# Silu as Exp and reciprocal in DeltaNet, and S5 passes emitted interleaved

**Profiler page.** The page is one execution under the profiler, slowest core; times in us unless marked ns, Lnnn a source line. Parts: engine busy times, 40 slices in busy tenths (PEclk is TensorE's granted clock), DMA queues, the critical chain, the costliest instruction groups (busy, mean ns, idle before and its releaser), DMA issues. The chain is left out here.

```text
span 12541.1 us, 142598 instructions; the slowest of 8 cores (12499.9 to 12541.1 us)
## 1 busy us (share of the span) xinstructions
PE 6983.9 (56%) x32288; PEld 3852.0 (31%) x32288; DVE 6451.3 (51%) x13303; ACT 4147.2 (33%) x9503; POOL 1726.9 (14%) x2267
## 2 busy tenths in 40 slices
PE   3757575679422212222497444544885757575788
PEld 1626253544100000000143212221343526262633
DVE  3444444453666666666445555555443544444444
ACT  4333333333223233323242222222324343434332
POOL 0101010100133343333200000000000101010100
PEclk7767676778655555555698666666886767676788
DMA  1000101012000000000131000100210000000022
GB/s 37 1 9 1 9 1 9 1 18 34 15 6 6 4 3 6 6 6 1 14 44 22 9 8 8 13 9 2 35 24 6 4 7 4 6 1 9 1 34 47
DMA packets 197897, 151.34 MB, mean 12 GB/s; under 512 B 113664, under 2 KB 164352, under 8 KB 197120
## 3 DMA queue, kind: packets, MB, share of 16 engines
q0 software_dynamic: 182576, 111.29, 7.6%
q1 hardware_dynamic: 14544, 30.93, 0.8%
HBM read 245.10 MB, written 8.39 MB: 20 GB/s over the span
## 5 line engine op out<-in xcount | busy, mean ns | idle before, releaser
L1207 PE MATMUL ps<-p_Ycs,p_Cp 128*128 128x512 bf16 x256 | 149.8, 585 | 2082.2 <-POOL p_Ysn L1201 2082.2
L285 DVE TENSOR_TENSOR sb_hT<-ps,sb_hT 128x512 f32<-128x512 f32 x1024 | 706.5, 691 | 1084.8 <-PE ps L281 976.7
L261 PE MATMUL ps<-sb_hn,p_w1b 128*128 128x512 bf16 x4096 | 927.9, 391 | 0.0
L281 PE MATMUL ps<-p_aT,p_w2b 128*128 128x512 bf16 x4096 | 915.2, 387 | 0.0
L774 ACT ACTIVATE p_Y<-ps 128x128 f32<-128x128 f32 x1536 | 402.4, 276 | 1057.3 <-PE ps L883 1000.8
L889 DVE TENSOR_TENSOR p_Rt<-ps,p_Rt 128x128 f32<-128x128 f32 x1536 | 424.7, 291 | 626.9 <-PE ps L887 585.9
L1207 PEld LDWEIGHTS ps<-p_Ycs,p_Cp 128*128 128x128 bf16 x256 | 26.6, 104 | 2306.8 <-issue 2306.8
L1173 ACT ACTIVATE p_sinT<-p_ang 128x512 f32<-128x512 f32 x256 | 161.1, 629 | 1705.2 <-DVE p_ang L1172 1705.1
L887 PE MATMUL ps<-p_Rt,p_X 128*128 128x128 f32 x3072 | 611.0, 327 | 46.1 <-DVE p_X L776 40.9
L268 ACT ACTIVATE p_rbuf<-ps 128x512 bf16<-128x512 f32 x512 | 305.7, 597 | 930.1 <-PE ps L261 928.8
L788 PE MATMUL ps<-sb_hn,p_wqkv 128*128 128x512 bf16 x1536 | 579.7, 551 | 36.6 <-ACT p_gsall L833 30.2
(11 more groups left out here) (326 smaller groups left out, 15399.5 us busy)
## 6 DMA issues: line engine op xcount, KB each, us to landing
p_w1b<-mlp_w POOLq DMA_DIRECT2D x32, 1024.0 KB, 17.0
p_w2b<-mlp_w POOLq DMA_DIRECT2D x32, 1024.0 KB, 10.8
p_wqkv<-gdn_w_in POOLq DMA_DIRECT2D x48, 256.0 KB, 6.2
sb_hT<-xT SPq DMA_DIRECT2D x4, 2048.0 KB, 19.8
p_Cf<-s_cpad SPq DMA_DIRECT2D x8, 1024.0 KB, 7.8
yT<-sb_hT SPq DMA_DIRECT2D x4, 2048.0 KB, 15.8
p_wgate<-gdn_w_in POOLq DMA_DIRECT2D x16, 256.0 KB, 8.2
p_wo<-gdn_w_out POOLq DMA_DIRECT2D x16, 256.0 KB, 7.1
```

What stands on the lines that cost most here:

```text
L261: fns = [lambda e, kc=kc, ps=ps, mc=mc, ts=ts: e.matmul(ps[:, :], lhsT=w1[:, kc, mc * 128:(mc + 1) * 128], rhs=hn[:, kc, ts], start=(kc == ...
L281: fns = [lambda e, mc=mc, ps=ps, dc=dc, ts=ts: e.matmul(ps[:, :], lhsT=w2[:, mc, dc * 128:(dc + 1) * 128], rhs=aT[:, mc, ts], start=(mc == ...
L285: S.op("dve", lambda e, ps=ps, dc=dc, ts=ts: e.tensor_tensor(out=hT[:, dc, ts], in0=ps[:, :], in1=hT[:, dc, ts], op=ALU.add), reads=[pt, ( ...
```

**Old kernel.**

- timed runs: 12633.36 and 12683.5 us, median 12658.43 us
- the profiled execution: 12542.62 us, span 12541.1 us
- busy: PE, DVE, ACT, POOL: 56%, 51%, 33%, 14%
- the stretch 3300 to 6900 us (S5): PE, DVE, ACT, POOL busy: 1237.92, 2164.82, 1081.43, 1115.13 us
- TensorE's granted clock there: 0.59 of full speed

**Reference program.**

```python
def gated_deltanet(h, ...):                     # layers 0 and 3
    qkv, gate, a_raw, b_raw = jnp.split(h @ w_in, [...], axis=-1)
    qkv = jax.nn.silu(causal_dwconv(qkv, conv_w))
    q = l2norm(q) * (GDN_DK ** -0.5);  k = l2norm(k)
    ...                                         # chunked delta rule -> o
    o = rmsnorm(o, o_norm_g) * jax.nn.silu(gate)
    return o @ w_out

def s5_mixer(h, ...):                           # layer 1: 64 groups of 64 complex states
    u = h @ w_in
    lam_bar = jnp.exp(lam * dt)
    bu = jnp.einsum('gpk,lbgk->lbgp', b_bar, ug)
    _, states = lax.associative_scan(combine, (a, bu), axis=0)
    y = jnp.real(jnp.einsum('gkp,lbgp->lbgk', c, states)) + d_skip * ug
    y = jax.nn.gelu(y)
    val, gt = jnp.split(y @ w_out, 2, axis=-1)
    return val * jax.nn.sigmoid(gt)
```

**Modification.** In the DeltaNet phase, each Silu becomes Exp of the negated input on ScalarE, then an add of 1, a reciprocal and a multiply on VectorE, with the tile `rstd` as scratch. In the S5 phase, a pass no longer emits its operations but collects them in two lists, `Tops` (angles, sine, cosine) and `Dops` (the rest); when all 32 passes of a block are collected, `Dops` of a pass is emitted alternating with `Tops` of the next one.

```diff
+                    sop("act", lambda e: e.activation(out=rsn[:, :], in_=acc[:, :], func=AF.Exp, scale=-1.0), reads=["acc"], writes=["rstd"])
+                    sop("dve", lambda e: e.tensor_scalar(out=rsn[:, :], in0=rsn[:, :], scalar1=1.0, scalar2=None, op0=ALU.add), reads=["rstd"], writes=["rstd"])
+                    sop("dve", lambda e: e.reciprocal(out=rsn[:, :], in_=rsn[:, :]), reads=["rstd"], writes=["rstd"])
                     if ch == 2:
-                        sop("act", lambda e, hsl=hsl: e.activation(out=fm[2][:, hsl], in_=acc[:, :], func=AF.Silu),
-                             reads=["acc"], writes=[("fm", 2, hf)])
+                        sop("dve", lambda e, hsl=hsl: e.tensor_tensor(out=fm[2][:, hsl], in0=acc[:, :], in1=rsn[:, :], op=ALU.mult),
+                             reads=["acc", "rstd"], writes=[("fm", 2, hf)])
                     else:
-                        sop("act", lambda e: e.activation(out=acc[:, :], in_=acc[:, :], func=AF.Silu), reads=["acc"], writes=["acc"])
+                        sop("dve", lambda e: e.tensor_tensor(out=acc[:, :], in0=acc[:, :], in1=rsn[:, :], op=ALU.mult), reads=["acc", "rstd"], writes=["acc"])
...
-                sop("act", lambda e, psg=psg, cq=cq: e.activation(out=gsall[:, 4 * cq:4 * cq + 4, :], in_=psg[:, :].rearrange("p (c v) -> p c v", v=128), func=AF.Silu),
-                    reads=[ptg], writes=["gsall"])
+                sop("act", lambda e, psg=psg: e.activation(out=rsn[:, :], in_=psg[:, :], func=AF.Exp, scale=-1.0), reads=[ptg], writes=["rstd"])
+                sop("dve", lambda e: e.tensor_scalar(out=rsn[:, :], in0=rsn[:, :], scalar1=1.0, scalar2=None, op0=ALU.add), reads=["rstd"], writes=["rstd"])
+                sop("dve", lambda e: e.reciprocal(out=rsn[:, :], in_=rsn[:, :]), reads=["rstd"], writes=["rstd"])
+                sop("dve", lambda e, psg=psg, cq=cq: e.tensor_tensor(out=gsall[:, 4 * cq:4 * cq + 4, :], in0=psg[:, :].rearrange("p (c v) -> p c v", v=128),
+                                                                    in1=rsn[:, :].rearrange("p (c v) -> p c v", v=128), op=ALU.mult),
+                    reads=[ptg, "rstd"], writes=["gsall"])
...
         def op(eng, fn, rd, wr):
-            S.op(eng, fn, reads=rd, writes=wr)
+            if cur["ops"] is None:
+                S.op(eng, fn, reads=rd, writes=wr)
+            else:
+                cur["ops"].append((eng, fn, list(rd), list(wr)))
...
+                    Tops, Dops = [], []
+                    cur["ops"] = Tops
                     op("act", ...)              # ang .. cosT_: angles, sine, cosine
...
+                    cur["ops"] = Dops
                     for q in range(1):          # Bp/Bs matmuls, kf, wv, scan, Ycs, Ysn, Cp/Cq matmuls
...
+                    cur["ops"] = None
+                    return Tops, Dops
...
+            emit(passes[0][0])
+            for n in range(len(passes)):
+                x, y = passes[n][1], (passes[n + 1][0] if n + 1 < len(passes) else [])
+                for k in range(max(len(x), len(y))):
+                    if k < len(x):
+                        emit([x[k]])
+                    if k < len(y):
+                        emit([y[k]])
```

More of the change, by code:

```diff
@@ L994, in dma @@
             S.op(eng, lambda e: e.dma_start(out=out, in_=in_), reads=list(reads), writes=[wtok], dsem=sem)
+        cur = {"ops": None}
         def op(eng, fn, rd, wr):
-            S.op(eng, fn, reads=rd, writes=wr)
+            if cur["ops"] is None:
+                S.op(eng, fn, reads=rd, writes=wr)
+            else:
+                cur["ops"].append((eng, fn, list(rd), list(wr)))
         HL = 512
@@ L1115, in mc_block @@
         def mc_block(mc):
+            passes = []
             dma("pool", wu[:, :, :], w_in[:, :, mc * 128:(mc + 1) * 128], "wu", "wu")
@@ L1182, in one_pass @@
                         pss, pts = self.PS.get()
[L1183 to L1186, removed]
+                        op("pe", lambda e, psz=psz, ts=ts: e.matmul(psz[:, :], lhsT=Bp[:, gl, :], rhs=ub[:, ts], start=True, stop=True),
+                           BP + UB, [ptz])
+                        op("pe", lambda e, pss=pss, ts=ts: e.matmul(pss[:, :], lhsT=Bs[:, gl, :], rhs=ub[:, ts], start=True, stop=True),
+                           BP + UB, [pts])
                         op("act", lambda e, pss=pss, qs=qs: e.activation(out=kf[:, qs], in_=pss[:, :], func=AF.Identity), [pts], ["kf"])
@@ L1206, in one_pass, with emit @@
                         last = (gl == 7)
-                        S.op("pe", [lambda e, ya=ya, qs=qs: e.matmul(ya[:, :], lhsT=Cp[:, gl, :], rhs=Ycs_[:, qs], start=False, stop=False),
-                                    lambda e, ya=ya, qs=qs: e.matmul(ya[:, :], lhsT=Cq[:, gl, :], rhs=Ysn_[:, qs], start=False, stop=last)],
-                             reads=["Cp", "Cq", tyc, tys, yt], writes=[yt])
+                        op("pe", [lambda e, ya=ya, qs=qs: e.matmul(ya[:, :], lhsT=Cp[:, gl, :], rhs=Ycs_[:, qs], start=False, stop=False),
+                                  lambda e, ya=ya, qs=qs: e.matmul(ya[:, :], lhsT=Cq[:, gl, :], rhs=Ysn_[:, qs], start=False, stop=last)],
+                           ["Cp", "Cq", tyc, tys, yt], [yt])
+                    cur["ops"] = None
+                    return Tops, Dops
                 for hf in range(4):
-                    one_pass(hf)
-            for gl in range(8 if stop3 > 3 else 1):
+                    passes.append(one_pass(hf))
+            for gl in range(8):
                 group(gl)
-            if stop3 <= 3:
-                return
+            def emit(ops):
+                for eng, fn, r, w in ops:
+                    S.op(eng, fn, reads=r, writes=w)
+            emit(passes[0][0])
[6 more added lines that the diff above has]
+                        emit([y[k]])
             for nt in range(4):
```

**Estimate beforehand.** Chains across engines, not one busy engine, were taken to bound both changed places. From 12650 us, DeltaNet's +981 us (435 + 246 + 300) and S5's -65 us gave 13560 us, between 13380 and 13740.

**After the run.** The kernel now needs 9.2% more time.

The changed kernel takes 13726.01 us (median of 11 runs, 13602.83 to 13777.78); the kernel before, run beside it, 12668.13 us (median of 10, 12475.54 to 12704.33). The ratio is 1.0918, with a 95% interval of 1.0847 to 1.0989: slower. The ratio leaves out runs in which one die was held back, which is why it stands above the ratio of the two medians, 13726.01 / 12668.13 = 1.0835. The profiled execution took 13711.09 us, its slowest core, core 0, 13709.5 us.

A forecast was written before the change was run, and what follows sets the result against it.

The forecast's parts named there:

- the right sign: Whole kernel: slower, 13560 us from 12650 us; chance 0.96 for slower by over 2%.
- the S5 term: S5 layer's 256 passes of 10.1 us: interleaving takes 0.25 us off each pass, -65 us.
- DeltaNet, forecast +981 us: DeltaNet layers: q and k tiles 435 us, v tiles 246 us and gate 300 us, sum +981 us.
- q and k tiles: DeltaNet's 128 q and k tiles: +4.8 - 1.3 - 0.1 = +3.4 us each, 435 us.
- v tiles: DeltaNet's 64 v tiles, paced by VectorE: from 4.7 to about 8.6 us each, 246 us.
- the gate: DeltaNet gate: four Silu of 2.65 us become four chains, 22 us; 16 heads at +18.7 us, 300 us.
- The table loads, forecast at 1.4 us a q or k tile: DeltaNet q/k loop: both loads go, saving 1.3 us at Silu and 0.1 before Ln, the latter mostly hidden.
- The rival in which the S5 interleaving pays 900 us back: S5: sine work closes the loop, passes fall to 6.6 us, time about 12660 us; within 2% had chance 0.03.

**Why the time came out above the forecast, with the right sign.**

The main cause of the outcome is the reciprocal on VectorE that came into DeltaNet's serial tile loop. It takes 3.35 us for 128x512, in 256 places, and nothing hides it: with DeltaNet changed and S5 as before the two DeltaNet phases took 3158 + 3155 us, and with the reciprocals left out of that 2721 + 2714 us, so 878 of the 999 us that these phases gained are the reciprocals.

The step of the forecast that failed is the S5 term: each of 256 passes was to become 0.25 us shorter, 65 us in all, and instead each became 0.23 us longer and the phase 71 us. On the forecast's base of 12650 us, the measured ratio of 1.0918 is 13811 us, above the range of 13380 to 13740; the median of 13726 us lies just inside it. Forecast was +910 us, and the ratio makes it +1161. Of the 251 us between them 136 are the S5 term, 18 are DeltaNet (+999 us for +981), 6 are rounding (981 - 65 = 916 was written as 910), and the 91 left are not in the phases that were changed; nearly all such time lies in MLP phases whose clock fell (last point).

- DeltaNet, forecast +981 us: measured +999 us (2659 + 2656 to 3156 + 3158 us). By parts: q and k tiles went from 10.72 to 14.31 us apart, 128 x 3.59 = 460 us (forecast 435); v tiles from 5.23 to 8.70 us apart, 3.47 us more (forecast 3.9); from the last v tile of a pair's first head to the next head's first tile, with the gate between them, 8.41 us became 30.46, and the second head's stretch with the chunks grew by 24 us (433.3 to 457.3), where a v tile and the gate were forecast at 22.6. The forecast put Exp, add, reciprocal and multiply at 5.5 us with the handoffs, against 0.7 for Silu, and the trace has 5.50 and 0.72. That the sum is good to 2% is in part luck: the q and k tiles were 25 us too low, the steps between v tiles some 20 us too high. For the gate, 22 us in place of 2.65 are 19.35 us a head, where the forecast took 18.7.
- The table loads, forecast at 1.4 us a q or k tile: with Identity for Silu, which leaves the work on ScalarE and takes the loads away, a tile gave back 1.13 us and both phases together 167 us. This term was 0.27 us too large, 35 us over 128 tiles, which is more than the 25 us missed on these tiles. Its mechanism held: of two loads of 1.28 us only that at Silu is on the loop; the one before Ln was hidden behind the eight matmuls of the next tile. The Trainium skill's page "ScalarE: Activation LUTs" ("What ACT_TABLE_LOAD costs") gives 1283 ns for the load, as the trace has it, and about 2.66 us for a whole switch; here the ACTIVATE behind a load starts 1.30 us after the load does (load at 231.33, Silu at 232.63, in the kernel before), so the measurement goes against the larger figure on this loop.
- S5, forecast -65 us: measured +71 us. The loop of a pass is the scan, GpSimd's two products Ycs and Ysn, the two output matmuls, the next pass's two input matmuls, a copy (kf) on ScalarE, a product on GpSimd, an add, and the next scan. Half of the step held: the sine and cosine work was not what closed this loop, and taking it forward moved neither the output matmuls, which go on waiting 8.3 us for Ysn, nor kf. The other half did not: no row stood behind the 0.25 us, and the forecast put the cost of the new order at nothing. The new order puts the cosine's last step on VectorE right after the scan, and so moves VectorE's next operation (ki, of 0.42 us, from the next pass's angle) from 0.35 us ahead of Ycs to almost the same moment: Ycs takes 1.50 instead of 1.26 us, and it lies on the loop. Passes went from 9.95 to 10.19 us, 256 x 0.23 = 59 us. With the S5 order changed alone, DeltaNet as before, the phase took 3118 us; with the cosine step moved behind the angle steps as well, passes were at 9.96 us and Ycs at 1.26 again, and the phase took 3058 to 3071 us (3031 to 3048 before).
- Between the angle and cosine steps on VectorE and GpSimd's products, the one that starts second loses the overlap less 0.14 us, in nearly every pass of the traces before and after. After the change ki has 0.38 us left when Ycs starts, and Ycs loses 0.24 (1.50 for 1.26); the angle step behind it overlaps Ycs by 1.01 us and loses 0.87 (1.56 for 0.69). In the kernel before, ki has 0.05 us left and Ycs loses nothing. VectorE's multiply that reads PSUM runs wholly beside GpSimd's product of kf in 225 passes of the kernel before and both keep their 0.69 and 1.27 us. In four passes of it the angle step started ahead of Ycs; then that step kept its 0.69 us and Ycs took 1.68 (core 5):

```profile
4106.21 0.69 DVE L1170 SCALAR_TENSOR_TENSOR p_ang<-p_ki,p_ang 128x512 f32<-128x512 int32 x1
4106.34 1.68 POOL L1200 TENSOR_TENSOR p_Ycs<-p_Wsc,p_cosT 128x512 bf16<-128x512 f32 x1 [3.08 <-DVE p_ki L1169]
```

- The Trainium skill, "SBUF — State Buffer" ("SBUF: two separate sides"), says that GpSimd shares one pair of ports with VectorE operations that run in a two-port performance mode or read two inputs from SBUF, and that whichever starts first holds the pair for its whole instruction while the other "fully blocks". The trace agrees on who waits, and but for the 0.14 us on how long; that the multiply reading one tile from SBUF and one from PSUM costs nobody anything fits it too.
- What the phases do not add up to goes with the clock of the MLP phases. Their work is untouched, and each takes 480 us at a granted clock of 0.97, but 507 to 558 us in the profiled execution of after where that of a core falls to 0.91 to 0.82. These are the last MLP phase on cores 0 and 5 of the execution of after (the stretch; busy us of PE, PEld, DVE, ACT, POOL with counts; granted clock; DMA share; GB/s):

```profile
13095.00:13639.00 544.00, 518.17 (x2039) 219.79 (x2080) 211.90 (x292) 174.44 (x265) 11.79 (x15) 0.84 0.19 32
...
12994.00:13474.00 480.00, 457.34 (x2080) 204.87 (x2080) 211.52 (x292) 174.56 (x265) 12.14 (x15) 0.96 0.22 36
```

  The same 2080 weight loads take 544 us at 0.84 and 480 at 0.96. The slowest core of after carries 164 us of this (13709.5 against 13545.4 us for core 5), that of before 63 us in one MLP phase. The medians over all runs do not show that the changed kernel brings more of it: 13726 us is 178 us above the 13548 of a core without such phases, and 12668 us is 193 us above the 12475 of one before, so between the medians the change cost 1058 us, close to 999 + 71. The ratio of 1.0918 compares runs of before that had less of it. Why the clock falls in some MLP phases and not in others is open.

The sign, and the size of the DeltaNet part, came from following the loop that closes a tile and adding durations of the same shapes. The rival in which the S5 interleaving pays 900 us back was rightly held unlikely, as the passes did not get shorter at all; its time of 12660 us takes off the 65 us as well, and without them it is 12650 + 981 - 900 = 12731 us.

**What to carry to other kernels.**

Before a function on ScalarE is spelled out on VectorE to save table loads, read one turn of the loop: the loads saved (here 1.1 us of 2.6 a tile, as the rest was hidden) stand against every operation put in (here 4.8 us), and here a reciprocal costs as much as five multiplies (3353 against 691 ns). Emitting the next pass's work earlier helps only if it stood ahead of something on the loop; find which operation of the loop each engine waits for, and if the work that closes the loop is still emitted after the same operation, the loop gets no shorter. Where VectorE and GpSimd work side by side, look at what VectorE starts just before a GpSimd operation on the loop: here a shift of 0.3 us there cost 0.24 us a pass.

**What the runs showed of the hardware.**

- A reciprocal of 128x512 f32 takes 3353 ns on VectorE, min to max within 2 ns over 192 of them; a product of two tiles of that shape takes 691 ns, an add of a constant 427.
- Exp, Ln, Square and Identity ran in DeltaNet's tile loop of the changed kernel with no table load at all; Silu between them cost two loads of 1283 ns each turn, one of them hidden.
- An operation of 0.42 us on VectorE that starts 0.04 us ahead of one on GpSimd makes that one take 1.50 us in 235 of 256 passes; where one of 0.40 us starts 0.35 us ahead, it takes 1.26 us, the least of any pass. Of two that overlap, the second loses the overlap less 0.14 us (0.24 of 0.38, 0.87 of 1.01); a multiply that reads PSUM beside a GpSimd product delays nothing and is not delayed.
